# Two 128x512 products of a sum over gathered experts, run instead as four 64x64-tile products side by side on TensorE

## The edit

- Each expert's product is cut into four of 64 rows by 64 columns by 512. The diagonal matrix is kept as 128x64 (its two 64x64 blocks on top of one another, scaled from a constant `diagonals`). For the left half of the columns the results of the two groups of 64 tokens go to their own partitions of bank 0; for the right half they go to each other's partitions of bank 1.
- After each pass ScalarE copies bank 1 to `H` (`take_swapped`), TensorE multiplies it by halves of the identity to put the two groups of tokens back (`set_right`), and VectorE waits for that before the second half of `add_experts`.
- The gathers, and ahead of them the 48 blocks of `in_wada`, have eight places and not nine; the weights of the first block have eight and not seven.
- `KEPT` grows by one block of `win1` and one of `wq` in layer 1: two loads of 1 MB fewer.
- `COND` moves to another small tile.

```diff
-GSLOTS = list(range(8)) + [12]
-WSLOTS = list(range(8, 12))
+GSLOTS = list(range(7)) + [12]
+WSLOTS = list(range(7, 12))
 WPLACES = WSLOTS + [13, 14, 15]
...
-C_ID, C_ND, C_IOTA, C_SEL, C_ONE, C_END = 0, 128, 640, 656, 680, 681
+BLOCK_ROWS = 64
+C_ID, C_ND, C_IOTA, C_SEL, C_ONE, C_DIAG, C_END = 0, 128, 640, 656, 680, 681, 681 + BLOCK_ROWS
...
-KEPT = dict(win=(5, 4), wout=(4, 1), wq=(5, 6))
+KEPT = dict(win=(5, 5), wout=(4, 1), wq=(5, 7))
...
-        DG = DGS.rearrange("p (b n) -> p b n", b=4)
+        DG = DGS[:, 0:4 * BLOCK_ROWS].rearrange("p (b n) -> p b n", b=4)
...
+        diagonals = CST[:, C_DIAG:C_DIAG + BLOCK_ROWS]
...
+            def set_right(p):
+
+                l, t = TILES[p]
+                pe.wait_ge(*at("a.swapped", p))
+                for z in range(2):
+                    m = mm(PS[z * 64:z * 64 + 64, 1, :], ident[:, (1 - z) * 64:(2 - z) * 64], H[:, t, 512:1024], True, True)
+                m.then_inc(*up("pe.right", p))
+
             def experts(p, b):
...
                 if b == 1 and p > 0:
+                    set_right(p - 1)
                     pe.wait_ge(*at("v.xe", *TILES[p - 1]))
                 pe.wait_ge(*at("a.diag", p, j))
                 x = weights(in_g, ("uv", p, j))
                 for hf in range(2):
-                    m = mm(PS[:, hf, :], DG[:, (p * 128 + j) % 4, :], x[:, 1024 + hf * 512:1536 + hf * 512], j == 0, j == 127)
+                    for z in range(2):
+                        rows, to = slice(z * 64, z * 64 + 64), slice((z ^ hf) * 64, (z ^ hf) * 64 + 64)
+                        m = mm(PS[to, hf, :], DG[rows, (p * 128 + j) % 4, :], x[rows, 1024 + hf * 512:1536 + hf * 512], j == 0, j == 127)
                 m.then_inc(*up("pe.vsum", p, j))
...
+            def take_swapped(p):
+
+                a.wait_ge(*at("pe.vsum", p, 127))
+                copy(H[:, TILES[p][1], 512:1024], PS[:, 1, :]).then_inc(*up("a.swapped", p))
+
             def experts(p, b):
                 if b == 0:
+                    if p > 0:
+                        take_swapped(p - 1)
                     return
...
-                copy(DG[:, n % 4, :], ident, AV[:, j:j + 1]).then_inc(*up("a.diag", p, b - 1))
+                copy(DG[:, n % 4, :], diagonals, AV[:, j:j + 1]).then_inc(*up("a.diag", p, b - 1))
...
                 for hf in range(2):
+                    if hf == 1:
+                        v.wait_ge(*at("pe.right", p))
                     x = X[:, t, hf * 512:(hf + 1) * 512]
...
+    cst[np.arange(128), C_DIAG + np.arange(128) % BLOCK_ROWS] = 1
```

More of the change, by code:

```diff
@@ L252, in build @@
         up, at, last, landed = T.up, T.at, T.last, T.landed
-        EPSC = sb("EPSC", 32)[:, 0:1]
+        FIRSTS = sb("FIRSTS", 32)
+        COND, EPSC = FIRSTS[:, 0:24], FIRSTS[:, 24:25]
         X = sb("X", 2048)[:, :].rearrange("p (t d) -> p t d", t=2)
@@ L277, in build @@
         CST = sb("CST", C_END)[:, :]
-        SC = sb("SC", 320)[:, :]
+        SC = sb("SC", 288)[:, :]
         MGB = sb("MGB", 1536)[:, :]
@@ L296, in sc @@
             return SC[:, o:o + w]
-        COND = sc("cond", 24)
         def slot(u):
@@ L930, in enter @@
                 project_A(0, 0)
-            drive(pre, head, early(), late(), experts, lambda p: None, enter)
+            drive(pre, head, early(), late(), experts, lambda p: set_right(p) if p == 3 else None, enter)
             def project(l, name, parts=(0, 1)):
@@ L1395, in enter @@
                 latent(0, 0)
-            drive(pre, head, early(), late(), experts, lambda p: None, enter)
+            drive(pre, head, early(), late(), experts, lambda p: take_swapped(p) if p == 3 else None, enter)
             def projected(l, name):
```

## The computation

```python
def expert_block(args):           # hc: 128 tokens x 1024, ec, gc: 128 tokens x 128
    hc, ec, gc = args
    uc = jnp.take(u, ec, axis=0)
    a = jnp.einsum('cd,ced->ce', hc, uc)
    act = jax.nn.gelu(a, approximate=False) * gc
    vc = jnp.take(v, ec, axis=0)
    return jnp.einsum('ce,ced->cd', act, vc)
...
x = x + g2 * peer_ffn(h2, peer_wq[l], peer_subkeys[l], peer_u[l], peer_v[l])
```

## The kernel as it stood

| | |
|---|---|
| median of 3 runs | 2220.84 us (2218.07 to 2220.99) |
| the profiled execution's own time | 2220.92 us |
| its span | 2218.9 us |
| TensorE matmul busy | 2025.9 us (91%), 8812 matmuls |
| VectorE busy | 1479.6 us (67%) |
| ScalarE busy | 814.7 us (37%) |
| granted clock of TensorE | 0.979 of full speed |
| moved by DMA | 739.36 MB, mean 333 GB/s |
| of it by the queue of the gathers | 587.24 MB |

### Profiler output for the unedited kernel

One profiled execution on the slowest core, in us unless ns is written; L12 is line 12 of the kernel. 1 busy time (PEld: TensorE's weight loads), 2 busy tenths in 40 slices (PEclk: granted clock), 3 DMA queues, 4 the chain that ended last, 5 costly groups with the idle time before them and its releaser, 6 DMA issues.

```text
span 2218.9 us, 25775 instructions
## 1 busy us (share of the span) xinstructions
PE 2025.9 (91%) x8812; PEld 1223.1 (55%) x8812; DVE 1479.6 (67%) x3293; ACT 814.7 (37%) x2373; POOL 622.9 (28%) x564
## 2 busy tenths in 40 slices
PE   6988998888998888999987988888999999999998
PEld 5555554443544443655543434335779945778953
DVE  2338867888576777778677677664657764557765
ACT  2215644545454444456444444443340001341000
POOL 1115444344444443444343544441000000000000
PEclk9999999999999999999999999999999999999999
DMA  9999999999999999999999999997242453252441
GB/s 394 426 410 426 395 426 427 427 426 427 427 426 427 425 427 381 419 412 389 427 426 427 427 427 426 426 427 324 108 186 114 155 196 129 96 209 77 174 169 66
DMA packets 104582, 739.36 MB, mean 333 GB/s; under 512 B 11874, under 2 KB 12290, under 8 KB 16003
## 3 DMA queue, kind: packets, MB, share of 16 engines
q0 software_dynamic: 80640, 587.24, 63.1%
q1 hardware_dynamic: 23812, 150.49, 17.4%
HBM read 736.64 MB, written 1.05 MB: 332 GB/s over the span
## 4 chain that ended last, share of the span: by engine, by line
PE 59%; DMA 20%; DVE 12%; ACT 6%; issue 2%; POOL 1%; DVEq 0%; ACTq 0%; POOLq 0%
PE PS L651 57%; DMA BIG<-in_uv,EID 16%; DVE BIG L1875 4%; DMA BIG<-in_wada 2%; DMA MOD<-in_uv,EID 2%; ACT DG L1142 1%; ACT L1355 1%; DVE MOD L1875 1%; DVE H L1528 1%; ACT AV L1142 1%; ACT L1346 1%; PE PS L763 1%; DVE BIG L1538 1%; DVE SC L1620 1%; PE PS L730 1%
## 5 line engine op out<-in xcount | busy, mean ns | idle before, releaser
L651 PE MATMUL PS<-BIG,DG 128*128 128x512 f32 (+1 forms) x2156 | 900.8, 585 | 145.5 <-ACT DG L1142 123.9
L1875 DVE CUSTOM_DVE_ANT_0 BIG<-BIG,H 128x1024 f32<-128x1024 f32 x455 | 558.1, 1227 | 275.5 <-DMA BIG<-in_uv,EID 245.4
L591 POOL DMA_INDIRECT BIG<-in_uv,EID x455 | 526.0, 1156 | 681.9 <-PE PS L651 643.2
L651 PEld LDWEIGHTS PS<-BIG,DG 128*128 128x128 f32 (+1 forms) x2156 | 342.4, 182 | 597.6 <-issue 301.5
L1355 ACT ACTIVATE AV<-AV 128x1 f32<-128x1 f32 x512 | 102.9, 201 | 555.0 <-DVE AV L1875 554.1
L651 PE MATMUL PS<-BIG,HT 128*128 128x256 f32 (+3 forms) x1216 | 292.2, 396 | 1.6 <-ACT HT L1142 0.9
L651 PEld LDWEIGHTS PS<-BIG,HT 128*128 128x128 f32 x1216 | 224.7, 191 | 65.0 <-issue 40.5
L651 PEld LDWEIGHTS PS<-HT,BIG 128*128 128x128 f32 x1664 | 210.1, 195 | 32.2 <-issue 28.9
L1142 ACT ACTIVATE DG<-CST,AV 128x128 f32<-128x128 f32 x512 | 205.5, 401 | 51.1 <-PE PS L651 3.7
L651 PE MATMUL PS<-HT,BIG 128*128 128x128 f32 (+1 forms) x1664 | 216.2, 286 | 0.0
L651 PE MATMUL PS<-BIG 128*128 128x512 f32 (+6 forms) x504 | 164.6, 497 | 0.0
(11 more groups left out here) (201 smaller groups left out, 1843.1 us busy)
## 6 DMA issues: line engine op xcount, KB each, us to landing
BIG<-in_wada POOLq DMA_DIRECT2D x43, 1024.0 KB, 19.0
BIG<-in_wup SPq DMA_DIRECT2D x32, 1024.0 KB, 6.4
BIG<-in_wdn SPq DMA_DIRECT2D x32, 1024.0 KB, 6.1
BIG<-in_win SPq DMA_DIRECT2D x27, 1024.0 KB, 7.7
BIG<-in_wq SPq DMA_DIRECT2D x21, 1024.0 KB, 9.1
BIG<-in_wout SPq DMA_DIRECT2D x19, 1024.0 KB, 9.1
BIG<-in_uv,EID POOLq DMA_INDIRECT x455, 16.8
MOD<-in_wada POOLq DMA_DIRECT2D x5, 1024.0 KB, 14.6
```

The costliest lines, as they stand in the source:

```text
L591: pool.e.indirect_dma_start(out=slot(u), out_offset=None, in_=I[f"uv{l}"], in_offset=bass.IndirectOffsetOnAxis(ap=EID[:, t * 128 + j:t * 1 ...
L651: return pe.e.matmul(dst, a, b, start=start, stop=stop)
L1875: v.e.tensor_tensor_reduce(out=slot(u)[:, 0:1024], in0=slot(u)[:, 0:1024], in1=H[:, t, :], scale=1.0, scalar=0.0, op0=ALU.mult, op1=ALU.ad ...
```

## Forecast, written ahead of the run

The prediction took DMA transfers at 426 to 427 GB/s to bound the first 27 of 40 slices, where the change acts. Its terms, -4.9 - 7 + 3, about -9 us, gave 2212 us, range 2199 to 2223.

## Measured

The edit hardly moved the run time (-0.19%).

The changed kernel takes 2214.83 us (median of 20 runs, 2212.71 to 2217.41) against 2219.00 us before (20 runs, 2215.05 to 2222.96): ratio 0.9981, 95% interval 0.9975 to 0.9987. That is 4.2 us less, or 0.19%. The profiled execution of it has a span of 2215.3 us, against 2218.9 us.

The account below looks back on a forecast made before the run.

Parts of the forecast that it names:

- The sum up to the last expert's product: Whole forecast: -4.9 us for bytes, -7 for dips, +3 for the lost place, copy and swap; about -9 us.
- Most of the time saved on TensorE is off the path: Experts' products, first block: some 0.9 us times 512 experts, 450 us of busy time saved, of which the end sees little.
- Two loads fewer are 4.9 us: Transfers: two loads fewer are 2.1 MB, at 427 GB/s 4.9 us saved.
- Quicker products fill half of the dips: Slices of 381, 419, 412 and 389 GB/s lack 14 us of transfer; quicker experts give back about half, 7 us.
- One place fewer and the swaps cost 3 us in the dips: Pass ends: one gather place, 2.46 us, less of reserve, plus copy and swap there; taken as 3 us lost.
- starve the queue: Less drastic slower case: eight gather places might starve the queue at every pass and end near 2228 us.
- After the last pass the shorter last product pays for the swap: After the last pass: the shorter last product offsets the swap, since VectorE adds the left half meanwhile; second block unchanged.
- about half: Each expert's product: 1.98 us for four instructions falls to about half if the four tiles really run side by side.
- The way to the other side, tiles that do not run side by side: Tiles sharing rows or a bank do not overlap: 3.4 us per expert, TensorE-bound, about 2700 us; slower overall had chance 0.14.

## Review

### Why the prediction was right, and where its sum missed

The forecast was 2212 us with a range of 2199 to 2223, faster with chance 0.73. The time is 2214.83 us, faster, by 4.2 us where about 9 had been forecast. The number 2212 lies nearer to the measured one than the forecast difference does, by luck: it was counted from 2220.84 us, the median of three executions, and over 20 executions the kernel before takes 2219.00 us.

**The cause of the outcome.** The first block, some 1520 us, is bound by transfers at 427 GB/s, so the time follows what the change does to the transfers, and in the profiles over half of what it gained there, 4.66 of 8.24 us, was lost where the second block begins. The two loads of 1 MB fewer are worth 5.5 us: put back, they made the changed kernel 0.25% slower. The four tiles, put alone into the kernel before, gave 0.09%, 2.0 us (ratio 0.9991, interval 0.9983 to 1.0000), what they lose at the end included. The ninth gather place given up took some 3.3 us back. These are the steps of one chain of kernels, so that they add up to the -4.2 us by construction, and taken in another order the shares differ: with the wide products kept, the same places and loads took 2219.36 us, ratio 0.9998, so on top of them the tiles are worth 3.8 us. Neither the loads nor the tiles are the whole gain.

**The sum up to the last expert's product: nearly right.** The forecast adds up to 8.9 us less, and in the profiles the last expert's product starts 8.24 us earlier, at 1523.79 us and not at 1532.03. The miss is what came behind that product, 4.66 us, which the forecast put at nothing.

**Most of the time saved on TensorE is off the path: right.** The profile has 234 us less matmul time, 1792.1 us for 2025.9, for 4.2 us of time. Near the end of the first block the products followed one another every 2.45 us or so, the pace of the transfers, before and after. Of the 450 us forecast for the experts' products 328 came, as many of them ran at the lower clock (below).

**Two loads fewer are 4.9 us: right,** with 5.5 us measured.

**Quicker products fill half of the dips, the stretches below 427 GB/s, 7 us: about right.** With the tiles alone the last expert's product started 7.41 us earlier, and the dips fell from 24.0 to 13.6 us of lost transfer.

**One place fewer and the swaps cost 3 us in the dips: about right in time.** From nine places to eight, with tiles and loads alike, the time grew by 0.15%, 3.3 us (intervals that just meet), and the dips from 13.6 to 19.8 us. Without the tiles the smaller reserve ate the saved bytes too: eight places and two loads fewer with the wide products took 2219.36 us, ratio 0.9998. With the tiles, a gather was on its way for a median of 17.7 us with nine places and 15.0 with eight; where a pass ends and GpSimd waits for TensorE, the queue runs dry sooner (from 1212 to 1224 us 427 GB/s before the change, 380 with the tiles and nine places, 336 after the change). Eight places did not starve the queue so far that the kernel became slower, as the forecast had feared.

**"After the last pass the shorter last product pays for the swap": this step failed.** The stretch from the last expert's product to the first transposes of the second block grew from 8.73 to 13.39 us, and the 678.1 us behind it did not change, so in this execution 4.66 us went straight into the time: of 8.24 us gained ahead, 3.58 were left. The prediction looked at VectorE, which does add the left half meanwhile; on that side it held where the clock was high: the input `H` of the transposes was ready 8.4 us after the last product's start with TensorE kept busy, against 8.7 before (9.9 in the changed kernel, whose last product was slow). But in TensorE's own order of work the swap stands ahead of two projections, and the transposes stand behind those. With the last swap left out the projections started 2.70 us sooner after the last product, the stretch was 9.92 us and the time 2212.77 us.

**The clock was not in the sum.** The last expert's eight instructions took 1.98 us, as long as the four wide ones before, and not "about half". The granted clock from 1522 to 1530 us is 0.50, which is 1.2 GHz; before the change it was 1.00, 2.4 GHz. At full clock the tiles do what was expected: 1.09 us. With 1.09 us of work every 2.45 us or so, where it had been 1.98, TensorE was granted the lower level for much of the time (0.68 from 1500 to 1522 us); then the swap and the 32 instructions of the projections, which are on the path, ran slowly: 1.97 and 8.95 us, against 1.08 and 7.17 at full clock. With one more product behind each of the last 16 experts the granted clock was 1.00, the stretch 10.09 us and the time 2213.03 us. So in the profiled execution about 2.8 to 3.3 of the 4.7 us are the clock, and 1.4 to 1.9 the swap. The clock's part is not the same in every execution: in the four profiles of kernels with tiles and no added products the projections took 8.95, 8.62, 8.16 and 7.17 us. The Trainium skill, "TensorE: Matmul & The Clock Gate", part 1, says that the throttled state is the default and activity releases it; this trace agrees, with 0.68 granted from 1500 to 1522 us in the changed kernel and 1.00 with the added products.

**The way to the other side, tiles that do not run side by side, did not come.** Eight instructions end within 1.09 us. The Trainium skill, "TensorEngine Tiling (Array Packing)", key properties, says that different tiles can execute in parallel, and the trace agrees. The Trainium skill, "TensorEngine Tiling (Array Packing)", gotcha 1, says that different row tiles cannot access one PSUM bank at the same time. Here two row tiles wrote different partitions of one bank. Four of the eight instructions write each bank, and four one after another take 1.98 us in the kernel before, so 1.09 us for all eight show no turn-taking, and the measurement decides.

What stays open: the ratios of kernels that differ by 2 us have overlapping intervals, so the shares of the tiles (2.0 us) and the places (3.3 us), and what a lower clock at the end costs in time, are each good to about 2 us. Nine places with two loads fewer was not tried. Whether the lower clock also deepened dips inside the first block was not tested.

### What to carry to other kernels

Where transfers bound a stage, count bytes and dips, and take busy time off the engine only for what it does to the dips; a buffer given up there has a price too. When a stage hands over to one that TensorE bounds, look at the engine's own order of work around the hand-over: a small step put in front of waiting products can be paid in full. Work taken off TensorE can lower its granted clock, and the next products on the path then pay; a few products into an idle bank ahead of the hand-over may be cheaper than the lower clock. Here they brought the clock back and the stretch from 13.39 to 10.09 us; the 1.6 us that the whole kernel gained by the ratio are not clear of noise.

### What the runs showed of the hardware

- The granted clock fell when TensorE's work was cut: the mean was 0.884 to 0.894 in all 20 executions of the changed kernel, against 0.979 in the profile before, and the same eight instructions took 1.09 or 1.98 us, a few us apart (at 1518.88 and 1523.79 us).
- Four 64x64 tiles, two of them writing one PSUM bank on different partitions, did the work of two wide products in 1.09 us, against 1.98 us for those, both at the higher clock.
- Adding 16 products (32 instructions) on TensorE did not slow the kernel: 2213.03 us against 2219.35 us before, ratio 0.9974, where the change without them has 0.9981.
